# A two-layer decoder trunk on one core: the first value-weight piece is loaded between the two tiles of x, and its product is done tile by tile ahead of the gate columns

**Profile.** How to read it: one execution, slowest core, us unless ns; L and a number is a source line. 1 busy time by engine, 2 the same in 40 slices (tenths; PEclk the granted TensorE clock), 3 DMA queues, 4 the chain that set the end, 5 groups by cost and what they waited for, 6 DMA issues and landing times.

```text
span 1413.8 us, 26032 instructions
## 1 busy us (share of the span) xinstructions
PE 1318.4 (93%) x10823; PEld 843.3 (60%) x10858; DVE 490.4 (35%) x1294; ACT 249.7 (18%) x497; POOL 40.1 (3%) x78
## 2 busy tenths in 40 slices
PE   7999899999997998998999898999989989989988
PEld 6885655555564555653588675565546555646633
DVE  4344532323222331334223646323333122333233
ACT  2213211111011110111132642211101011111111
POOL 1000000000000000000100130000000000000000
PEclk9999999999999999999999999999999999999999
DMA  9833589999999999999953024799999999999970
GB/s 329 295 120 127 220 355 421 421 421 421 421 409 421 420 420 420 421 420 299 302 170 120 31 68 179 298 388 420 422 421 421 419 420 420 421 420 421 420 313 30
DMA packets 98876, 470.25 MB, mean 333 GB/s; under 512 B 24224, under 2 KB 42864, under 8 KB 45904
## 3 DMA queue, kind: packets, MB, share of 16 engines
q1 hardware_dynamic: 94832, 453.08, 79.8%
q0 software_dynamic: 3936, 15.63, 3.6%
HBM read 467.63 MB, written 1.05 MB: 332 GB/s over the span
## 4 chain that ended last, share of the span: by engine, by line
PE 79%; DMA 14%; DVE 4%; ACT 2%; issue 1%; SPq 0%; POOL 0%; DVEq 0%; ACTq 0%
PE work L1166 20%; PE work L1199 13%; DMA ring<-in_exp_w_down 11%; PE work L1153 10%; PE acc L1217 7%; PE work L819 6%; PE work L828 5%; PE acc L1479 4%; PE acc L854 4%; DMA ring<-in_exp_w_up 1%; PE work L1045 1%; PE work L1127 1%; PE acc L1137 1%; DMA ring<-in_mlstm_w_in 1%; PE work L1172 1%
## 5 line engine op out<-in xcount | busy, mean ns | idle before, releaser
L1166 PE MATMUL work<-ring,z 128*64 128x256 f32 (+1 forms) x4096 | 367.1, 391 | 28.0 <-DMA ring<-in_exp_w_up 27.8
L1166 PEld LDWEIGHTS work<-ring,z 128*64 128x64 f32 (+1 forms) x4096 | 225.4, 128 | 160.8 <-issue 53.2
L1199 PE MATMUL work<-ring,hid 128*64 128x512 f32 (+1 forms) x1024 | 193.2, 637 | 28.8 <-DMA ring<-in_exp_w_down 20.4
L1153 PE MATMUL work<-onehot,bufC 128*128 128x128 bf16 x1664 | 158.2, 226 | 0.0
L1153 PEld LDWEIGHTS work<-onehot,bufC 128*128 128x128 bf16 x1664 | 138.2, 147 | 14.6 <-issue 14.0
L1199 PEld LDWEIGHTS work<-ring,hid 128*64 128x64 f32 (+1 forms) x1024 | 58.3, 132 | 126.5 <-issue 112.8
L1153 PE MATMUL work<-onehot,bufA 128*128 128x128 bf16 x832 | 119.5, 225 | 0.0
L2207 DVE TENSOR_TENSOR silu<-silu,work 128x256 f32<-128x256 f32 x36 | 15.2, 421 | 262.7 <-ACT silu L1667 262.7
L1217 PE MATMUL acc<-bufB,hot_T 128*128 128x512 bf16 x264 | 88.7, 380 | 2.2 <-issue 1.9
L819 PE MATMUL work<-xT,ring 128*128 128x256 f32 x384 | 85.0, 384 | 2.2 <-DMA ring<-in_mlstm_w_in 2.0
L1153 PEld LDWEIGHTS work<-onehot,bufA 128*128 128x128 bf16 x832 | 86.6, 146 | 0.0
(11 more groups left out here) (383 smaller groups left out, 1256.5 us busy)
## 6 DMA issues: line engine op xcount, KB each, us to landing
ring<-in_exp_w_gate SPq DMA_DIRECT2D x130, 1024.0 KB, 17.5
ring<-in_exp_w_up SPq DMA_DIRECT2D x130, 1024.0 KB, 19.5
ring<-in_exp_w_down SPq DMA_DIRECT2D x130, 1024.0 KB, 19.3
ring<-in_mlstm_w_in SPq DMA_DIRECT2D x12, 1024.0 KB, 12.5
ring<-in_ple_gate_w SPq DMA_DIRECT2D x8, 1024.0 KB, 16.2
ring<-in_nsa_w_in SPq DMA_DIRECT2D x6, 1024.0 KB, 7.9
ring<-in_mlstm_w_out SPq DMA_DIRECT2D x4, 1024.0 KB, 12.2
ring<-in_nsa_w_in SPq DMA_DIRECT2D x16, 256.0 KB, 5.2
```

What stands on the lines that cost most here:

```text
L1153: ins = mm(dst, x_part[s][:, t, k::KD], onehot[:, hot, t, 0:n_slots], start=(s == 0 and t == 0), stop=(s == 2 and t == NT - 1))
L1166: last = mm(ps[slots, col:col + FF], xg[:, k, slots], wk, start=(k == 0), stop=(k == KD - 1))
L1199: ins = mm(banks[half][b * size:(b + 1) * size, :], turned[:, c:c + size], wk, start=(k == 0), stop=(k == 1))
```

**Starting point.**

| | us |
|---|---|
| median of 3 runs | 1415.52 (1414.24 to 1419.42) |
| profiled execution, time | 1415.57 |
| profiled execution, span | 1413.8 |
| TensorE (PE) busy | 1318.4 (93%) |
| VectorE (DVE) busy | 490.4 (35%) |
| ScalarE (ACT) busy | 249.7 (18%) |
| mean granted clock of TensorE | 0.977 |

**Computes.**

```python
def mlstm_mixer(x, w_in, conv_w, ig_bias, fg_bias, norm_g, w_out):
    qk, v, o, ig, fg = split_cols(x @ w_in, [2 * H * dk, H * dv, H * dv, H, H])   # 1024, 1024, 1024, 8, 8 columns
    q, k = jnp.split(jax.nn.silu(causal_dwconv(qk, conv_w)), 2, axis=-1)
    ...
    lf = jax.nn.log_sigmoid(fg.astype(f32) + fg_bias.astype(f32))
    ...
    _, h = lax.scan(mlstm_chunk_step, init, (c4(q), c4(k), c4(v), c3(ig), c3(lf)))
    ...
    out = hn * jax.nn.sigmoid(o.astype(f32))
    return out.astype(x.dtype) @ w_out

def reference(x, ...):
    for i in range(DEPTH):
        y = mlstm_mixer(...) if i % 4 == 0 else nsa_mixer(...)
        x = layer_norm(ALPHA * x + y, ln_g[i, 0], ln_b[i, 0])
        f = moe_ffn(x, ...)                       # 64 experts, 8 per token, one shared expert
        x = layer_norm(ALPHA * x + f, ln_g[i, 1], ln_b[i, 1])
        x = x + (jax.nn.sigmoid(x @ ple_gate_w[i]) * (p[i] @ ple_w[i])).astype(x.dtype)
    return x
```

**Change tried.** The piece of the first 256 value columns is loaded first, between the loads of the first and the second tile of x, and the four query/key pieces follow. TensorE turns the first tile, multiplies it by the value piece, turns the second tile, multiplies it too, and goes on to the gate columns. The numbers of the groups, and so their banks, change: the first value group is the third group, and "gateT" follows the query/key groups. ScalarE copies the value product right after its copies of x.

```diff
--- before.py
+++ after.py
@@ -75,7 +75,7 @@
 
 def mlstm_groups():
     pair = lambda name, i: [(name, 2 * i), (name, 2 * i + 1)]
-    groups = [("x0T", g) for g in range(4)] + ["gates", "convT"] + [("qk", g) for g in range(4)] + [("v", 0), "gateT"] + [("B", g) for g in range(4)]
+    groups = [("x0T", 0), ("x0T", 1), ("v", 0), ("x0T", 2), ("x0T", 3), "gates", "convT"] + [("qk", g) for g in range(4)] + ["gateT"] + [("B", g) for g in range(4)]
     for i, filler in enumerate([("v", 1), ("v", 2), ("v", 3), ("o", 0), ("o", 1)]):
         groups += [filler] + (pair("num", i - 1) if i else []) + (pair("S", i) if i < MH // 2 else [])
     return groups + [("o", 2), ("o", 3)] + [("mT", g) for g in range(4)]
@@ -93,6 +93,7 @@
 
 
 
+MLSTM_PIECES = [4, 0, 1, 2, 3] + list(range(5, 12))
 NSA_PIECES = {"q0": 0, "q1": 1, "q2": 2, "q3": 3, "kc": 4, "vc": 5, "ks": 6, "kw": 8, "vs": 7, "vw": 9}
 NPAIR = NH // 2
 
@@ -234,7 +235,7 @@
 _rows = 0
 ROWS_BEFORE_LOOP = []
 for _layer in range(DEPTH):
-    _names = ([("qk", g) for g in range(4)] + [("v", g) for g in range(4)] + [("o", g) for g in range(4)] if _layer == 0
+    _names = ([("v", 0)] + [("qk", g) for g in range(4)] + [("v", g) for g in range(1, 4)] + [("o", g) for g in range(4)] if _layer == 0
               else list(NSA_PIECES))
     for _j, _g in enumerate(_names):
         USED[PIECE_MIX[_layer] + _j] = ("bank", AT[(_layer, _g)])
@@ -615,12 +616,13 @@
 
             sp.dma_start(x[:, 0], a["x"][0, 0:P]).then_inc(sem("ld_x0"), 16)
             sp.dma_start(const[:, 0:P], a["consts"][:, 0:P]).then_inc(sem("ld_ident"), 16)
+            load(0, col(a["mlstm_w_in"][0], 256 * MLSTM_PIECES[0]))
             sp.dma_start(x[:, 1], a["x"][0, P:T]).then_inc(sem("ld_x1"), 16)
             for layer in range(DEPTH):
                 w_in = a["mlstm_w_in" if layer == 0 else "nsa_w_in"][0]
                 w_out = a["mlstm_w_out" if layer == 0 else "nsa_w_out"][0]
                 n0 = PIECE_MIX[layer]
-                for j in range(PIECES_MIX[layer]):
+                for j in range(0 if layer else 1, PIECES_MIX[layer]):
                     if layer == 1 and j < 4:
 
                         wait_slot(n0 + j)
@@ -631,7 +633,7 @@
                                 src = w_in.rearrange("(p k) n -> p k n", k=KD)[:, :, lo:lo + NDH]
                                 sp.dma_start(dst[:, :, c, par, :], src).then_inc(landed[(n0 + j) % RING], 16)
                     else:
-                        load(n0 + j, col(w_in, 256 * (j if layer == 0 else list(NSA_PIECES.values())[j])))
+                        load(n0 + j, col(w_in, 256 * (MLSTM_PIECES[j] if layer == 0 else list(NSA_PIECES.values())[j])))
                 for j in range(4):
                     load(PIECE_OUT[layer] + j, row(w_out, j))
                 n0 = PIECE_LOOP[layer]
@@ -860,7 +862,14 @@
 
             def mlstm():
                 pe.wait_ge(sem("ld_ident"), 16)
-                transposes(0, "x0T", x[:], [(sem("ld_x0"), 16), (sem("ld_x1"), 16)])
+                for t in range(NT):
+                    transposes_of(0, "x0T", x[:], (sem(f"ld_x{t}"), 16), t)
+                    v0 = piece(PIECE_MIX[0]).rearrange("p (k c) -> p k c", k=KD)
+                    wait_tile(0, "x0T", t)
+                    ps = work[AT[(0, ("v", 0))] % NB_WORK]
+                    for k in range(KD):
+                        last = mm(ps[:, t * 256:(t + 1) * 256], xT[:, k, t * P:(t + 1) * P], v0[:, k, :], start=(k == 0), stop=(k == KD - 1))
+                full(last, (0, ("v", 0)))
                 for g in range(4):
                     wait_read(pe, (0, ("x0T", g)))
                 pe.wait_ge(sem("ld_gw"), 16)
@@ -873,9 +882,8 @@
                 ps = wait_free(pe, (0, "convT"))
                 full(nc.tensor.transpose(ps[:, 0:32], conv_in[:], ident[0:32, 0:32]), (0, "convT"))
                 for g in range(4):
-                    proj_T(0, ("qk", g), PIECE_MIX[0] + g)
-
-                proj_tok(0, ("v", 0), PIECE_MIX[0] + 4)
+                    proj_T(0, ("qk", g), PIECE_MIX[0] + 1 + g)
+
                 pe.wait_ge(sem("grows"), 1)
                 pe.wait_ge(sem("ld_const"), 16)
                 ps = wait_free(pe, (0, "gateT"))
@@ -1532,7 +1540,15 @@
                 nc.scalar.copy(xT[:, 4 * half:4 * half + 4, t * P:(t + 1) * P], src).then_inc(sem("xT2_read_act"), 1)
 
             def mlstm():
+                def values(g):
+                    ps = wait_full(act, (0, ("v", g)))
+                    src = ps[:, :].rearrange("p (t h e) -> p t h e", t=NT, h=2)
+                    for t in range(NT):
+                        last = nc.scalar.copy(v_aug[:, t, 2 * g:2 * g + 2, 0:MDV], src[:, t])
+                    free(last, (0, ("v", g)))
+
                 copies_T(0, "x0T", xT)
+                values(0)
 
                 act.wait_ge(sem("gabs"), 1)
                 chain.step(af(gbuf[:, 2, :], gbuf[:, 2, :], ACT.Exp, scale=-1.0))
@@ -1543,19 +1559,11 @@
                     wait_read(act, (0, ("qk", g)))
                     v = qk[:, 2 * g:2 * g + 2, :]
                     af(v, v, ACT.Silu).then_inc(sem("qk_ready"), 1)
-                def values(g):
-                    ps = wait_full(act, (0, ("v", g)))
-                    src = ps[:, :].rearrange("p (t h e) -> p t h e", t=NT, h=2)
-                    for t in range(NT):
-                        last = nc.scalar.copy(v_aug[:, t, 2 * g:2 * g + 2, 0:MDV], src[:, t])
-                    free(last, (0, ("v", g)))
-
                 def gate(g):
                     ps = wait_full(act, (0, ("o", g)))
                     src = ps[:, :].rearrange("p (t c) -> p t c", t=NT)
                     free(af(sig_o[:, :, g * 256:(g + 1) * 256], src, ACT.Sigmoid), (0, ("o", g)))
 
-                values(0)
                 for h in range(MH):
                     wait_read(act, (0, ("B", h // 2)))
                     af(decay(h), decay(h), ACT.Exp).then_inc(sem("decay_ready"), 1)
```

**Predicted.** TensorE was taken as the limit from 15.42 us on. Query/key products starting 8.0 us later, minus 6.9 removed, plus 1.9 waiting gave +3.0 us; +0.5 us for a slow stretch made 1419.0 us, range 1415.0 to 1423.5.

**Effect.** The kernel now needs 0.69% more time.

| | before | changed |
|---|---|---|
| median | 1413.66 us (6 runs, 1412.33 to 1419.42) | 1424.18 us (6 runs, 1421.87 to 1427.10) |
| ratio | | 1.0069, 95% interval 1.0055 to 1.0083 |
| profiled execution: time, span | 1415.57, 1413.8 us | 1421.87, 1420.1 us |

The changed kernel is slower by 0.7%, about 9.8 us by the ratio (the two medians of the table lie 10.5 us apart). In a second set of runs it stood at 1.0078 (1.0061 to 1.0095).

The account below looks back on a forecast made before the run.

Parts of the forecast that it names:

- the likeliest case: Whole kernel: 1419.0 us, from a sum of +3.0 us and a +0.5 us share; chance within 0.5% 0.85.
- the forecast's +3.0 us: Up to the B products: query/key products start 8.0 us later, 6.9 us product removed, about 1.9 us lost waiting.
- The gaps are small, 2 us before the first query/key piece.: TensorE before 15.42 us: second tile turned, copied and multiplied by gate columns by about 13.4, only 2 us idle.
- The value piece lands at 8.2 to 11.0 us, taken as 9.6.: Front: half in at 6.70 us, the rest at 350 GB/s (8.2) or the slow query/key rate (11.0).
- Half the product takes 3.5 us.: Front, first value product by halves: 3.5 us each, ending at 13.1 and 19.5 us around the second tile's turning.
- 0.5 us allowance: Behind the new early idle time: likely share of one more slow stretch of 1.7 us.
- The second tile stands behind the megabyte.: Front loads: 1 MB of value weights now ahead of x's second tile, there at 6.70 us before; turning and copying 2.9 us.
- The query/key products take as long as before.: Behind the front: the forecast moved only the query/key products' start, 8.0 us later.
- The third B product waits for VectorE, 1.9 us.: Behind query/key products: its bank comes free some 4.1 us after the last one, TensorE arrives after 2.2; about 1.9 lost.
- The delay passes through to the end.: Behind the first layer's mixer: the expert loop begins when the mixer is done, so the delay stays in the total.

**Why the prediction got the direction and missed the size.**

The forecast was 1419.0 us, 3.5 above before, with 1415.0 to 1423.5 as the range and 0.13 for a loss above 0.5%. Measured were 1424.18 us, a loss of 0.7%: the likeliest case gave about a third of the loss, and the median lies just above the range.

**The main cause.** Two costs add up against 6.9 us of product saved. One is in front of the query/key products: TensorE waits for the first value piece (1 MB), which lands at 11.8 to 14.2 us, runs the first half of its product at the low clock, and only then turns the second tile, multiplies again and does the gate columns, so that the query/key products start 11.8 to 14.6 us later than the 15.42 us of before. The other is behind them: the value product had covered VectorE's convolution of the last query/key product, and without it TensorE waits 1.9 us in the middle of the B products (they spread the gate rows) and works on at the low clock. With the front put back (the value product whole, right ahead of the query/key products) and only the cover lost, the kernel was 4.1 us slower than before (ratio 1.0029, 1.0017 to 1.0041), with both costs it was 9.8 (1.0069). So by the times about 4 us belong to the lost cover and about 6 to the front. The two traces of the changed kernel put 4.9 and 5.2 us on the lost cover and 3.2 and 6.0 on the front.

Against the forecast's +3.0 us the mixer of the first trace ended 8.2 us later. The query/key products started 3.8 us later than forecast (the piece 2.2 too late, the first half product 2.8 too slow, the second tile 1.2 faster), they ran 1.7 faster, and the lost cover cost 3.0 more.

- **"The gaps are small, 2 us before the first query/key piece."** Right, and a reason that little could be won. Before, TensorE was idle for only 2.0 us ahead of them, as both tiles were turned and the gates done by 13.4 us while the weights were still on their way; the change turned this parallel stretch into a chain that starts with the arrival of 1 MB.

- **"The value piece lands at 8.2 to 11.0 us, taken as 9.6."** This step failed, low by 2.2 to 4.6 us. It was used from 11.83 us on in one trace of the changed kernel and 14.15 in another, and from 13.0 to 13.4 in three edited kernels with the same loads. With GpSimd's 1073 KB load of constants held back it was used from 10.48 us on, and the ratio was 1.0044 against 1.0078 for the changed kernel timed beside it. Even the slow end of the estimate, from the rate at which the query/key piece of before came in, was too early for a piece that comes in beside those loads. They are not the whole of it: without them it was still 0.9 us later than the estimate. The forecast let the bytes arrive in the order of issue, but 2.5 MB had moved in the first 10 us where the loads up to and with the piece make 1.7, so later loads took a part of the rate. The Trainium skill says in DMA: Bandwidth & Descriptors, section Queues, rings and completion order, that each DMA engine takes turns between the queues it has work for. These two runs agree: taking work out of the second queue brought the piece forward, from 14.15 to 10.48 us.

- **"Half the product takes 3.5 us."** The second half did (3.69), the first took 6.31 and 6.76. Its 16 instructions took 394 ns each against 231 in the second half, that is, mostly at half speed. TensorE had been idle for 5.0 us before, and before that had done only eight transposes. The granted clock reads 1.00 there, so in this place the durations are what shows the slow stretch. With 20 transposes of the identity in the gap the same half took 3.72 us in one trace, and in another 5.41, most of it with a granted clock of 0.50, which is 1.2 of 2.4 GHz. A single instruction lasted 634 ns under that 0.50, the same 634 ns in the slow half of the changed kernel, and 379 ns in its second half. The loads beside it are not the reason, as the same half took 3.72 us under the same load of the DMA engines (share 1.03 against 1.04). The Trainium skill, TensorE: Matmul & The Clock Gate, section Part 1: The HAM clock gate (the "warmup" mystery), gives half rate as the state of an idle or cold array; the slow half behind 5.0 us without work agrees with it. In the forecast this was a 0.5 us allowance; this term of the sum was mis-sized and cost 2.8 to 3.3 us.

- **"The second tile stands behind the megabyte."** True and harmless. The tile landed at 14.5 us, and TensorE reached its transposes at 17.97 us without any wait on its load, because the first half product ended later still. Turning and copying took 1.7 us instead of the 2.9 assumed, mostly since the transposes ran at 131 ns each (1.05 us for eight) instead of 246 (1.97 us for the first tile's eight).

- **The query/key products take as long as before.** The forecast moved only their start and so held their length, 29.50 us, with the slow stretch of 1.7 us at the first of them. They took 27.84 us, and the granted clock stood at 1.00, where before it had been 0.66 from 15 to 20 us. Behind the gates the query/key products now follow at once, where 2 us of idle time stood before. That the forecast's total is not further off is partly owed to this.

- **"The third B product waits for VectorE, 1.9 us."** The wait is there with this size: 1.9 us in the changed kernel, and 1.9 with the front put back. (From the forecast's own rows it comes out at 1.8: VectorE is done 3.95 us behind the product and not 4.1, TensorE arrives after 2.12 and not 2.2.) Since the gate rows come 14 us later in one of these kernels and not in the other, the later gates play no part in it. But the step was mis-sized, as it stopped at the idle time. The granted clock fell within the wait, some 0.9 us behind its start, and after it the remaining eight B instructions took 3.78 us, 472 ns each instead of 222, and the next product 9.79 us instead of 8.79; the granted clock was 0.59 from 60 to 70 us. The stretch cost 4.9 us, not 1.9. With the wait removed by idle banks the two stretches fell from 17.6 to 14.3 us, not to the 12.7 of before: the clock fell all the same during the B products, which had already preceded a slow product in the kernel before. So the wait itself accounted for 3.3 of the 4.9 us in this trace. In the trace with the idle banks and the transposes the clock did not fall at all and the two stretches took 11.0 us, so how the cost divides is not settled. In the times the gain of the idle banks alone was not clear of noise (1.0065 against 1.0069 and 1.0078).

- **"The delay passes through to the end."** Right. From the mixer's last transposes to the end of the span it took 1297.1 us before, 1295.3 and 1297.7 in two traces of the changed kernel, and 1294.7 to 1299.7 over the traces of all kernels here. So beyond this scatter the expert loops, whose loads run at 420 GB/s, gave nothing back.

**What stays open.** The kernel with three groups in idle banks and 20 transposes in the first gap ended its mixer in one trace within 0.3 us of the kernel before, but its median stayed 0.8% above it, with 13 us between its fastest and slowest execution, and the transposes alone made the kernel slower (1.0109). The mean granted clock of the slowest executions was lower (0.966 to 0.969 against 0.975 and 0.976 of the traced ones), but two executions with 0.975 and 0.976 were slower than the traced one by 4.0 and 3.3 us as well. When the clock falls after the same work, and when not, these runs don't settle. The difference between 6.3 us in the first pair of spans and 10 in the medians is explained in part: the piece's arrival alone differs by 2.3 us between executions, and the part behind the mixer by 2.4. With GpSimd's loads held back the median fell by 4.9 us, while the mixer ended 3.8 us earlier than in one trace of the changed kernel and 0.8 earlier than in the other; how much of the 4.9 is the arrival is not shown.

**What to carry to other kernels.**

Before an early gap is filled with a product, look at when its weights can be there. Here they came 5.0 to 7.2 us after TensorE had run out of work, and work that had run beside the loads became a chain behind them. When a product is taken out of the middle, look at what it had covered: here the reader of a PSUM bank four groups back, which the following groups reached 1.9 us too early. Price a new wait of TensorE with the slow stretch that may come behind it: here the place with 1.9 us of idle time cost 4.9, of which 3.3 came back in one trace without the wait.

**What the runs showed of the hardware that was not expected.**

- A load is not done when the bytes ahead of it are through. With GpSimd's loads held back, the windows of 0 to 5 and 5 to 10 us moved 0.77 and 1.69 MB (153 and 338 GB/s), 2.5 MB in all, while the first tile, the identity, the value piece and the gate columns make 1.7 MB, and the piece was used only from 10.48 us on. GpSimd's constants were not yet issued then (12.13 us), so loads issued behind the piece in its own queue had moved bytes before it was complete.
- The start of a transfer-bound front differs between executions of the same code: 11.83 and 14.15 us, while two of the compute stretches behind it repeat to hundredths (27.84 and 27.84, 7.83 and 7.84) and a third does not (9.79 and 10.03).
- The granted clock can read 1.00 where matmuls run at half speed: in the first half product of the changed kernel the instructions take 394 ns each on average between 11.8 and 18.1 us against 231 later, and a single one lasts 634 ns, as in another trace under a recorded 0.50.
